# Layer 0's loads in another order with three more homes, the second half's squares and scales spread over three engines, and rope's cosine part kept in PSUM

## The chip, the cores and the metric

The kernel runs on all 8 cores of one Trainium2 chip. Cores 0 to 3 each take four prompt sequences of 256 positions, cores 4 to 7 one sample of 1024 positions each, so every core has 1024 positions of 1024 features. No core talks to another. The metric is device time in microseconds (us) of the slowest core. The kernel before takes 845.86 us, the median of 3 runs (845.28 to 846.14).

## The reference, cut to what matters

```python
h = _rms_norm(x, g_norm1) * (1.0 + sc1) + sh1       # sh, sc, ga: columns of silu(c) @ w_ada + b_ada
proj = h @ w_in
a, uv, p, r = jnp.split(proj, [2 * GROUP_W, 4 * GROUP_W, 5 * GROUP_W], axis=-1)
ya = _conformer_conv(a, ...)                         # gate, 31 taps, layer norm, silu, @ conv_pw
yb = _chunk_gmlp(uv, ...)                            # u * (ws @ v + b)
yc = _multiscale_pool(p, ...)                        # window means minus p, @ pool_w
yd, s_new = _retention(r, ...)                       # q, k of both directions are rotated (axial rope)
x = x + ga1 * (jnp.concatenate([ya, yb, yc, yd], axis=-1) @ w_out)
h = _rms_norm(x, g_norm2) * (1.0 + sc2) + sh2
gt, up = jnp.split(h @ w_ffn_in, 2, axis=-1)
x = x + ga2 * ((jax.nn.silu(gt) * up) @ w_ffn_out)
```

Two such layers follow each other, then one last RMS norm. The rotation of a query or key `z` is `z * cos + swap(z) * sin`, where `swap` exchanges two blocks of 16 features and the sign is in the sine table.

## The kernel before, in words

Features lie on the 128 partitions and positions along the free dimension. `xT` holds x as [128, 2 halves, 8 feature tiles, 512 positions] in f32, `hT` the normed and modulated h in bf16. All instructions are written out by hand, one list for each engine; semaphores (`Sig`, `Ring`) link them. An engine runs its list in order.

**Stages of a layer.** `pe_heads` makes the queries and keys: 16 units (s, h, half), with s = 0 for keys and 1 for queries, the eight units of position half 0 first. Each unit is a projection of eight matmuls (L463) into one bank of the ring `big` (3 banks). VectorE multiplies the bank by the cosine table and by the sine table into two bf16 tiles `raw` (L1147, L1148). One unit later TensorE adds the two in a bank of the ring `duo` by two matmuls, with `ident` (L470) and with the swap matrix `Pm` (L471), and ScalarE copies the sum to `QK` (L863). Then come `pe_pool_proj`, `pe_values` (L516), `pe_conv_proj`, `pe_attention`, `pe_gated`, `pe_out_proj` (L742) and `pe_ffn` (L463 again, then L777).

**Norm.** For each half ScalarE squares eight tiles of x into `sqb` (L816), VectorE adds them in pairs (L1103), TensorE sums over partitions (`pe_stats`, L452), ScalarE takes the root (`act_rs`, L825 and L828). VectorE scales x into one of four tiles `ntmp` (`dve_scale`, L1113), ScalarE adds the shift and writes `hT` (`act_shift`, L834). Half 1 of the first norm is done while the head units of half 0 run: in layer 0 at unit 3 (`H1_AT`), since x's second half arrives then; in layer 1 at unit 0.

**Modulation.** The 12 chunks `('ada', l, cc)` of w_ada give shift, scale and gate columns: `pe_mod` (L444, 32 small matmuls in a bank of `duo`), then `dve_mod_fin` (a transpose L1088 and an addition L1090). Chunks 2, 3, 0, 1 come first of all; the others are spread over the layer, where `LATE_MODS` says.

**Loads.** All weights are f32 in HBM and are cast to bf16 by the DMA. They go through `wring`, four slots of 1 MB. `_chunk_order` lists the chunks and the slot of each. GpSimd issues them one after another (`pool_load`, L1430 and L1433); before each it waits until the last reader of the slot's former chunk is done. A wait there holds everything behind it in GpSimd's list, the pooling windows (`pool_windows`, L1452 to L1469) among it. The SP queue carries x, small tables and the outputs. x's second half (L1495) is issued once the first quarter of the key weights (`head_in[0][0]`) has landed.

## Time and profile before

| what | value |
| --- | --- |
| median of 3 runs | 845.86 us |
| the profiled execution's own time | 847.41 us |
| its span, slowest core (6) | 845.8 us |
| spans of the 8 cores | 838.3 to 845.8 us |
| TensorE matmul busy | 765.5 us (90%) |
| VectorE, ScalarE, GpSimd busy | 347.1, 310.7, 113.3 us |
| q0 (GpSimd's loads), share of 16 DMA engines | 65.4% |

The profile is of one execution. A row of a timeline has start, duration, engine, line, operation and tiles, and in brackets the idle time of the engine ahead of it with what ended it. PEclk is the clock that TensorE was granted: 1.00 is 2.4 GHz and 0.50 is 1.2 GHz.

### The profile page before, as it was taken

What the parts mean: (1) busy time and instruction counts of PE and PEld (TensorE: products, weight loads), DVE (VectorE), ACT (ScalarE), POOL (GpSimd) and SP (SyncE); (2) the same over time, 40 slices, a digit from 0 to 9 for tenths busy, and PEclk for the clock granted to TensorE, in tenths of its full rate; (3) what the DMA queues carried; (4) which work ended last, traced back from release to release, by engine and by line L of the source; (5) the groups of instructions that cost most, each with busy time, mean ns of one, the idle gap of its engine ahead of it and who ended that gap; (6) DMA issues with size and microseconds to landing.
All of it is one profiled execution on the core that took longest, in us unless ns stands there. A gap on an engine that the chain in (4) does not pass through costs nothing.

```text
span 845.8 us, 14137 instructions; the slowest of 8 cores (838.3 to 845.8 us)
## 1 busy us (share of the span) xinstructions
PE 765.5 (90%) x5101; PEld 358.2 (42%) x5184; DVE 347.1 (41%) x581; ACT 310.7 (37%) x529; POOL 113.3 (13%) x152
## 2 busy tenths in 40 slices
PE   0269899789999999999999999889999999999994
PEld 0124345434444444444443444544444444444442
DVE  4337366757622222231246647675641111211144
ACT  3245355757911111131134236587831111111211
POOL 1200421310110101111130052310110000001110
PEclk9679999989999999999999999999999999999998
DMA  9996894883849987559999263685539353328893
GB/s 178 167 230 102 120 159 92 135 137 71 150 68 158 157 166 139 96 101 144 154 138 159 47 108 70 120 138 101 93 76 181 55 96 58 61 47 152 146 209 126
DMA packets 33026, 103.74 MB, mean 123 GB/s; under 512 B 2240, under 2 KB 3008, under 8 KB 32448
## 3 DMA queue, kind: packets, MB, share of 16 engines
q0 software_dynamic: 28928, 92.22, 65.4%
q1 hardware_dynamic: 4032, 10.62, 3.9%
q8 instruction: 45, 0.74, 0.4%
q14 instruction: 21, 0.17, 0.1%
HBM read 189.79 MB, written 5.24 MB: 231 GB/s over the span
## 4 chain that ended last, share of the span: by engine, by line
PE 76%; DMA 11%; DVE 4%; issue 4%; ACT 4%; POOL 1%; DVEq 0%; ACTq 0%; SPq 0%; POOLq 0%
PE ps L463 44%; PE ps L777 18%; DMA wring<-w_ada 5%; PE ps L742 4%; PE ps L516 3%; DMA wring<-w_rk 2%; DMA xT_sb<-xT 2%; PE ps L589 1%; DMA wring<-w_vv 1%; PE ps L444 1%; DVE ntmp L1113 1%; DVE xT_sb L1337 1%; PE ps L471 1%; PE ps L470 1%; ACT sqb L816 1%
## 5 line engine op out<-in xcount | busy, mean ns | idle before, releaser
L463 PE MATMUL ps<-hT,wring 128*128 128x512 bf16 x1934 | 440.6, 381 | 7.4 <-issue 2.6
L463 PEld LDWEIGHTS ps<-hT,wring 128*128 128x128 bf16 x1984 | 191.6, 98 | 238.8 <-issue 16.2
L1346 DVE TENSOR_TENSOR arena<-ps,arena 128x512 bf16<-128x512 f32 x88 | 60.8, 691 | 223.6 <-PE ps L463 220.8
L777 PE MATMUL ps<-arena,wring 128*128 128x512 bf16 x690 | 151.9, 379 | 0.7
L1042 ACT ACTIVATE arena<-ps 128x512 f32<-128x512 f32 x88 | 52.6, 598 | 231.7 <-PE ps L463 231.6
L777 PEld LDWEIGHTS ps<-arena,wring 128*128 128x128 bf16 x704 | 68.9, 98 | 83.1
L1337 DVE SCALAR_TENSOR_TENSOR xT_sb<-ps,mod,xT_sb 128x512 f32<-128x512 f32 x64 | 48.0, 750 | 129.6 <-PE ps L777 109.9
L816 ACT ACTIVATE sqb<-xT_sb 128x512 bf16<-128x512 f32 x80 | 46.6, 621 | 123.7 <-DVE xT_sb L1337 110.4
L742 PE MATMUL ps<-yTm,wring 128*128 128x512 bf16 x248 | 56.5, 379 | 2.0 <-ACT yTm L980 1.1
L444 PE MATMUL ps<-wring,silu_c 128*32 128x128 bf16 x768 | 17.2, 239 | 41.1 <-DMA wring<-w_ada 40.1
L1433 POOL DMA_DIRECT2D wring<-w_ffi x22 | 15.7, 716 | 277.6 <-PE ps L444 210.0
L834 ACT ACTIVATE hT<-ntmp,mod 128x512 bf16<-128x512 f32 x64 | 43.0, 712 | 26.1 <-DVE mod L1090 14.7
L1113 DVE SCALAR_TENSOR_TENSOR ntmp<-xT_sb,modA,rs_n 128x512 f32<-128x512 f32 x64 | 44.8, 745 | 8.8 <-ACT rs_n L828 7.4
L1433 POOL DMA_DIRECT2D wring<-w_ffo x32 | 22.9, 716 | 176.0 <-PE ps L777 98.7
L742 PEld LDWEIGHTS ps<-yTm,wring 128*128 128x128 bf16 x256 | 24.7, 98 | 31.0 <-issue 1.5
L863 ACT ACTIVATE arena<-ps 128x512 bf16<-128x512 f32 x32 | 19.1, 597 | 42.1 <-PE ps L471 42.1
L444 PEld LDWEIGHTS ps<-wring,silu_c 128*32 128x32 bf16 x768 | 12.8, 105 | 48.7 <-issue 48.5
L516 PE MATMUL ps<-wring,hT 128*128 128x512 bf16 x124 | 30.0, 390 | 3.1 <-DMA wring<-w_vv 2.8
L1147 DVE TENSOR_TENSOR arena<-ps,arena 128x512 bf16<-128x512 f32 x32 | 22.1, 689 | 22.6 <-PE ps L463 22.6
L1433 POOL DMA_DIRECT2D wring<-w_ada x24 | 17.3, 723 | 79.7 <-PE ps L463 33.4
L1277 DVE TENSOR_TENSOR arena<-ps,dmaskT 128x512 bf16<-128x512 f32 x32 | 20.6, 685 | 12.4 <-PE ps L572 12.3
L1103 DVE TENSOR_TENSOR sqb<-sqb 128x512 bf16<-128x512 bf16 x40 | 16.1, 420 | 21.1 <-ACT sqb L816 21.1
(137 smaller groups left out, 542.1 us busy)
## 6 DMA issues: line engine op xcount, KB each, us to landing
wring<-w_ada POOLq DMA_DIRECT2D x24, 1024.0 KB, 15.9
wring<-w_ffi POOLq DMA_DIRECT2D x22, 1024.0 KB, 10.1
wring<-w_ffo POOLq DMA_DIRECT2D x32, 704.0 KB, 7.8
wring<-w_dg POOLq DMA_DIRECT2D x4, 1088.0 KB, 15.7
xT_sb<-xT SPq DMA_DIRECT2D x4, 1024.0 KB, 13.6
wring<-w_wo POOLq DMA_DIRECT2D x4, 1024.0 KB, 10.4
yT<-xT_sb SPq DMA_DIRECT2D x16, 256.0 KB, 3.6
wring<-w_rk POOLq DMA_DIRECT2D x8, 256.0 KB, 15.1
```

What stands on the lines that cost most here:

```text
L444: ins = e.matmul(prow[g * 32:(g + 1) * 32, 0:128].rearrange("p (q j) -> p q j", q=4), lhsT=silu_c[:, kt, :], rhs=wv[:, kt, :, g, :], start ...
L463: ins = e.matmul(pst[:], lhsT=wv_kt(kt), rhs=hT[:, kt, HS[half]], start=(kt == 0), stop=(kt == 7))
L516: ins = e.matmul(pst[:], lhsT=hT[:, kt, c * 128:(c + 1) * 128], rhs=wv[:, kt, :], start=(kt == 0), stop=(kt == 7))
L742: ins = e.matmul(pst[:], lhsT=wv[ct // 4][:, kt, (ct % 4) * 128:(ct % 4 + 1) * 128], rhs=yT[:, kt, HS[half]], start=(kt == 0), stop=(kt == 7))
L777: ins = e.matmul(pst[:], lhsT=wv[:, j, :], rhs=act[:, j, HS[half]], start=(j == 0), stop=(j == 21))
L816: e.activation(out=sqb[:, kt, :], in_=xT[:, half, kt, :], func=AF.Square).then_inc(sq_done.mark(l, w, half, kt), 1)
L834: e.activation(out=hT[:, kt, HS[half]], in_=ntmp[:, kt % 4, :], func=AF.Identity, bias=mod_l[l][:, 24 * w + kt:24 * w + kt + 1], scale=1.0 ...
L1042: e.activation(out=sgt[:, n % 2, :], in_=big.of('G', l, j, half)[:], func=AF.Silu).then_inc(big.by_act.mark('G', l, j, half), 1)
L1113: e.scalar_tensor_tensor(out=ntmp[:, kt % 4, :], in0=xT[:, half, kt, :], scalar=modA_l[l][:, 8 * w + kt:8 * w + kt + 1], in1=rs_n[:, half, ...
L1337: e.scalar_tensor_tensor(out=xT[:, half, ct, :], in0=pst[:], scalar=mod_l[l][:, gate + ct:gate + ct + 1], in1=xT[:, half, ct, :], op0=ALU. ...
L1346: e.tensor_tensor(out=act[:, j, HS[half]], in0=big.of('Up', l, j, half)[:], in1=sgt[:, n % 2, :], op=ALU.mult).then_inc(big.by_dve.mark('U ...
L1433: e.dma_start(out=wring[:, slot_of[i], 0:n], in_=d_w[name[0]][_chunk_row(name)], max_dma_last_dim=8192).then_inc(slot_in[slot_of[i]].mark( ...
```

## The change

It has four parts.

1. **Loads of layer 0.** Three buffers that are idle early become homes for chunks: `yT` (two chunks, ada 4 and 5), `sqb` (ada 6, once the statistics of half 1 are read) and `ntmp` (ada 7, once half 1 is shifted). The pool and value weights are asked for ahead of ada 4 and 5. ada 8 to 11 and the output weights have other slots and places. Layer 1's order is the old one with slots renamed. `pe_mod` calls of layer 0 move: 4 stays at unit 14, 5 behind the pool projection, 6 into the values, 7 to attention step 3, 8 and 9 into `pe_gated`, 10 and 11 into the feed-forward (`n` = 2 and 4).
2. **x's second half** is issued once ada 1 has landed, and the small tables behind it once the last query weights have. Its squares follow ScalarE's copies of units 1 and 2, the pairs VectorE's units 2 and 3, the statistics unit 4 (layer 1: unit 1).
3. **Scales.** For half 1 of the first norm, in both layers, tiles 0, 2, 3, 5, 6 are multiplied by the root on GpSimd (`pool_scales`); the modulation's factor is then the `scale` of ScalarE's shift. VectorE keeps tiles 1, 4, 7.
4. **Rope.** VectorE writes z * sin to `raw` (now four tiles) and z * cos in place over z in the PSUM bank. TensorE adds `Pm @ raw` onto the bank; the `ident` matmul goes. Heads use the three banks of `big` and the two of `turn` in turn (`qk_ring`).

```diff
-H1_AT = (3, 0)
+STATS_AT = (4, 1)
+SCALE_DVE = ({5: 1, 6: 4, 7: 7}, {3: 1, 4: 4, 5: 7})
+SCALE_POOL = (0, 2, 3, 5, 6)
+SHIFT_AT = ({5: (0, 1, 2), 6: (3, 4, 5), 7: (6, 7)}, {3: (0, 1), 4: (2, 3), 5: (4, 5), 6: (6, 7)})
+HOME_Y, HOME_SQ, HOME_N = (4, 5), 6, 7
...
+    order += [(('rk', 0), 0), (('rq', 0), 1), (('pool', 0), 2), (('vv', 0), 3), (('ada', 0, 4), HOME_Y[0]), (('ada', 0, 5), HOME_Y[1]),
...
+        homes = [wring[:, i, :] for i in range(NSLOT)]
+        homes += [yT[:, 4 * i:4 * i + 4, :].rearrange("p a b -> p (a b)") for i in range(2)]
+        homes += [sqb.rearrange("p a b -> p (a b)"), ntmp.rearrange("p a b -> p (a b)").bitcast(BF16)]
...
+        qk_ring = [(big, big, big, turn, turn)[u % 5] for u in range(16)]
...
         def pe_rope(e, l, u):
             s, h, half = UNITS[u]
-            e.wait_ge(big.by_dve.sem, big.by_dve.at('qk', l, s, h, half))
-            ps2 = duo.take(e, 'rope', l, u)
-            e.matmul(ps2[:], lhsT=ident, rhs=raw[:, 0, u % 2, :], start=True, stop=False)
-            e.matmul(ps2[:], lhsT=Pm, rhs=raw[:, 1, u % 2, :], start=False, stop=True).then_inc(duo.full.mark('rope', l, u), 1)
+            e.wait_ge(qk_rot.sem, qk_rot.at(l, u))
+            e.matmul(qk_ring[u].of('qk', l, s, h, half)[:], lhsT=Pm, rhs=raw[:, u % 4, :], start=False, stop=True,
+                     skip_group_check=True).then_inc(rope_done.mark(l, u), 1)
...
         def act_heads(e, l):
             for u, (s, h, half) in enumerate(UNITS):
...
+                if u == STATS_AT[l]:
                     act_rs(e, l, 0, 1)
...
+                for kt in SHIFT_AT[l].get(u, ()):
+                    act_shift(e, l, 0, 1, kt)
+                e.wait_ge(rope_done.sem, rope_done.at(l, u))
...
+                e.tensor_tensor(out=raw[:, u % 4, :], in0=pst[:], in1=sinP[:, HS[half]], op=ALU.mult)
+                e.tensor_tensor(out=pst[:], in0=pst[:], in1=cosT[:, HS[half]], op=ALU.mult).then_inc(qk_rot.mark(l, u), 1)
+                if l == 0 and u in (2, 3):
+                    dve_pairs(e, 0, 0, 1, 4 * u - 8, 4 * u - 6)
+                if u in SCALE_DVE[l]:
+                    dve_scale(e, l, 0, 1, SCALE_DVE[l][u])
...
+        def pool_scales(e, l):
+
+            e.wait_ge(rs_done.sem, rs_done.at(l, 0, 1))
+            for kt in SCALE_POOL:
+                e.wait_ge(h_done.sem, h_done.at(l, 0, 1 - (kt < 4), (kt - 4) % 8))
+                e.tensor_tensor(out=ntmp[:, kt % 4, :], in0=xT[:, 1, kt, :], in1=rs_n[:, 1, :], op=ALU.mult).then_inc(
+                    n_pool.mark(l, 0, 1, kt), 1)
...
+            scales_after = {('ada', 0, 5): 0, ('vv', 1): 1}
...
-            e.wait_ge(head_in[0][0].sem, head_in[0][0].at(0))
+            e.wait_ge(*w_here(('ada', 0, FIRST_MODS[3])))
...
+            e.wait_ge(head_in[1][3].sem, head_in[1][3].at(0))
```

**GpSimd's list of layer 0**, from the large table load to the windows of the second pooling tile. Before:

```order
L1481 DMA spbf_sb<-spbf 128x2560
L1433 DMA wring<-w_ada 128x2x2048 [waits duo_full] x2
L1433 DMA wring<-w_pool 128x2048 [waits duo_full]
L1433 DMA wring<-w_vv 128x2x2048 [waits duo_full]
L1433 DMA wring<-w_conv 128x2x2048 [waits big_full]
L1433 DMA wring<-w_dg 128x4x1088 [waits big_full] x2
L1439 TENSOR_SCALAR arena<-arena,sp_sb 128x3x8 [waits big_by_act]
```

And now:

```order
L1529 DMA spbf_sb<-spbf 128x2560
L1472 DMA wring<-w_pool 128x2048 [waits duo_full]
L1472 DMA wring<-w_vv 128x2x2048 [waits duo_full]
L1472 DMA yTm<-w_ada 128x2x2048 x2
L1480 TENSOR_TENSOR ntmp<-xT_sb,rs_n 128x512 [waits rs_done,h_done]
L1480 TENSOR_TENSOR ntmp<-xT_sb,rs_n 128x512 [waits h_done] x4
L1472 DMA sqb<-w_ada 128x2x2048 [waits solo_full]
L1472 DMA wring<-w_conv 128x2x2048 [waits big_full]
L1472 DMA wring<-w_dg 128x4x1088 [waits big_full] x2
L1486 TENSOR_SCALAR arena<-arena,sp_sb 128x3x8 [waits big_by_act]
```

The pool and value loads (w_pool, w_vv) no longer stand behind ada 4 and 5, whose homes are free from the start, and five scales stand between ada 5 and ada 6.

**TensorE around the statistics of half 1 in layer 0** (L452 before, L468 now; head_in1_0 is the first quarter of the query weights). Before:

```order
L463 MATMUL ps<-hT,wring 128x512 [waits head_in0_3,big_by_dve,h_done]
L463 MATMUL ps<-hT,wring 128x512 x7
L470 MATMUL ps<-arena,spbf_sb 128x512 [waits big_by_dve,duo_by_act]
L471 MATMUL ps<-arena,spbf_sb 128x512
L452 MATMUL ps<-sqb,ones_bf 128x512 [waits solo_by_act,sq_pair]
L452 MATMUL ps<-sqb,ones_bf 128x512 [waits sq_pair] x3
L463 MATMUL ps<-hT,wring 128x512 [waits head_in1_0,big_by_dve,h_done]
L463 MATMUL ps<-hT,wring 128x512 x7
```

And now:

```order
L479 MATMUL ps<-hT,wring 128x512 [waits head_in0_3,h_done]
L479 MATMUL ps<-hT,wring 128x512 x7
L485 MATMUL ps<-arena,spbf_sb 128x512 [waits qk_rot]
L479 MATMUL ps<-hT,wring 128x512 [waits head_in1_0,h_done]
L479 MATMUL ps<-hT,wring 128x512 x7
L485 MATMUL ps<-arena,spbf_sb 128x512 [waits qk_rot]
L468 MATMUL ps<-sqb,ones_bf 128x512 [waits solo_by_act,sq_pair]
L468 MATMUL ps<-sqb,ones_bf 128x512 [waits sq_pair] x3
L479 MATMUL ps<-hT,wring 128x512 [waits head_in1_1,big_by_act,h_done]
```

The first query unit stands ahead of the statistics now, and each unit has one rope matmul instead of two.

## Rows read from the trace of the kernel before

**Rows 1.** Spans and granted clock of cores.
```profile
core 5: 845.0 us, clock 0.987
core 6: 845.8 us, clock 0.974
core 7: 838.3 us, clock 0.977
```

**Rows 2.** Waits of TensorE on core 6, whole span: total us, times, longest.
```profile
PE ps L444 <- DMA wring<-w_ada: 40.1, 6, 19.9
PE ps L452 <- DVE sqb L1103: 9.1, 5, 3.2
...
PE ps L516 <- DMA wring<-w_vv: 2.8, 1, 2.8
```

**Rows 3.** Timeline of TensorE on core 6, layer 0: start us, us.
```profile
33.02 1.04 PE L444 MATMUL ps<-wring,silu_c 128*32 128x128 bf16 x32 [4.71 <-DMA wring<-w_ada]
39.52 1.04 PE L444 MATMUL ps<-wring,silu_c 128*32 128x128 bf16 x32 [5.46 <-DMA wring<-w_ada]
...
60.22 0.58 PE L452 MATMUL ps<-sqb,ones_bf 128*128 128x512 bf16 x1 [0.45 <-DVE sqb L1103]
60.59 3.46 PE L463 MATMUL ps<-hT,wring 128*128 128x512 bf16 x8
...
73.39 0.38 PE L463 MATMUL ps<-hT,wring 128*128 128x512 bf16 x1 [0.23 <-ACT hT L834]
...
76.21 1.89 PE L463 MATMUL ps<-hT,wring 128*128 128x512 bf16 x8
...
78.37 1.89 PE L463 MATMUL ps<-hT,wring 128*128 128x512 bf16 x8
...
100.90 2.35 PE L516 MATMUL ps<-wring,hT 128*128 128x512 bf16 x6 [2.76 <-DMA wring<-w_vv]
...
157.63 0.40 PE L572 MATMUL ps<-arena 64*128 64x128 bf16 x8 [1.29 <-DVE mod_t L1088]
...
171.91 1.04 PE L444 MATMUL ps<-wring,silu_c 128*32 128x128 bf16 x32 [4.83 <-DMA wring<-w_ada]
173.29 3.19 PE L463 MATMUL ps<-hT,wring 128*128 128x512 bf16 x7 [0.33 <-issue]
```

**Rows 4.** Stretches of core 6: busy us (instructions) of each engine, PEclk, DMA share, GB/s.
```profile
56.00:58.00 2.00, 0.02 (x1) 0.00 (x0) 0.00 (x0) 0.64 (x2) 0.00 (x0) 0.50 1.03 268
...
80.00:90.00 10.00, 9.68 (x104) 4.65 (x104) 5.93 (x12) 6.34 (x19) 1.61 (x3) 1.00 0.32 54
```

**Rows 5.** Loads issued on core 6 at 41.07, 41.6 and 28.86 us: KB, us to landing.
```profile
xT_sb<-xT SPq DMA_DIRECT2D x1, 1024.0 KB, 11.4
...
xT_sb<-xT SPq DMA_DIRECT2D x1, 1024.0 KB, 15.8
...
wring<-w_rq POOLq DMA_DIRECT2D x1, 256.0 KB, 23.5
```

**Rows 6.** GpSimd on core 6: when ada 8 of layer 0 is issued.
```profile
156.90 0.71 POOL L1433 DMA_DIRECT2D wring<-w_ada  x1 [2.92 <-PE ps L444]
```

**Rows 7.** Durations on core 6: ns min/median/max of L1148, L1169, L1469.
```profile
L1148 DVE TENSOR_TENSOR arena<-ps,arena x32: 677/680/682, 45.3 to 488.1; 128x512 bf16<-128x512 f32 x32
...
L1169 DVE TENSOR_TENSOR yTm<-arena,qdec x8: 1215/1238/3371, 112.7 to 510.9; 128x1024 bf16<-128x1024 bf16 x8
...
L1469 POOL TENSOR_TENSOR arena<-arena,sp_sb x16: 238/244/1230, 109.8 to 544.4; 64x32 f32<-64x32 f32 x16
```

**Rows 8.** Groups by line on core 6: busy us, mean ns of one.
```profile
L834 ACT ACTIVATE hT<-ntmp,mod 128x512 bf16<-128x512 f32 x64 | 43.0, 712 | 26.1 <-DVE mod L1090 14.7
...
L1452 POOL TENSOR_TENSOR arena<-arena 128x1084 f32<-128x1084 f32 x4 | 8.0, 1988 | 4.4 <-DVE yTm L1195 4.1
```

**Rows 9.** TensorE's waits on core 5 from 42 to 214 us.
```profile
PE ps L444 <- DMA wring<-w_ada: 2.2, 1, 2.2
PE ps L516 <- DMA wring<-w_vv: 2.1, 1, 2.1
```

More of the change, by code:

```diff
@@ L453, in pe_stats, with pe_project @@
             ins.then_inc(solo.full.mark('stats', l, w, half), 1)
-        def pe_project(e, wv_kt, l, w, half, *key, fine=False):
-            pst = big.take(e, *key)
+        def pe_project(e, wv_kt, l, w, half, *key, fine=False, ring=big):
+            pst = ring.take(e, *key)
             if not fine:
@@ L726, in pe_gated @@
             pe_pm(e, l, 1, 1)
-            for cc in late[3:]:
-                pe_mod(e, l, cc)
+            if l == 0:
+                pe_mod(e, 0, 9)
         def pe_out_proj(e, l):
```

163 lines of the change are left out of this document (90 added, 73 removed).

## The prediction

> **What bounds the kernel now.** I read the cores first. Core 6 is the slowest with 845.8 us, core 5 takes 845.0 and core 7 only 838.3 [rows 1]; the same list with other arrival times of its loads costs 7 us more or less, so waits for loads are in the result. The page gives TensorE 90% busy: 765.5 of 845.8 us, 80 us idle. The waits say where [rows 2]: 40.1 us for modulation weights, 9.1 us for the pairs of squares, 2.8 us for the value weights. The timeline places them. The first four modulation chunks arrive one by one until 39.5 us, with the DMA engines full from the start; the change leaves that alone. Behind it TensorE stands in three places that the change touches: ahead of half 1's statistics, whose last matmul is at 60.22 us because x's second half lands late; ahead of the values at 100.9 us; and ahead of modulation chunk 8 at 171.9 us [rows 3]. After each stand the granted clock is 0.50, the lower level (1.2 GHz), for some matmuls more [rows 4]: six value matmuls take 2.35 us and seven projections 3.19 us, where eight take 1.89 at full clock [rows 3]. The DMA engines are only 0.32 busy from 80 to 90 us [rows 4]: the two late loads are late because they were issued late (a slot was not free), not because the DMA was full. From the feed-forward on TensorE is nearly full, and the change adds and takes little there.
>
> **Half 1's statistics and the ninth unit (layer 0).** x's second half is issued behind ada 1, near 39.5 us, and not at 41.1 behind the first key weights. Its two parts now take 11.4 and 15.8 us [rows 5], landing at 52.5 and 57.4; I take the same, 1.6 us earlier: 55.8. The squares have only their order changed: from landing to the last statistics matmul's end it is 60.8 - 57.4 = 3.4 us, so the statistics end at 59.2 and not 60.8. One unit more stands ahead of them. Its query weights land at 28.86 + 23.5 = 52.4 us now [rows 5]; x shares the engines earlier, so I add the same 1.6: 54.0, and the unit ends at 56.0, inside the stand. Behind the statistics come three units: the first at half clock, 3.5 us [rows 3], the other two 1.94, with 0.2 for its rope matmul: ready for the ninth unit at 66.8. It needs the eight shifted tiles of half 1. The root is done 1.4 us after the statistics, at 60.6. GpSimd takes (1988 / 1084) x 512 = 0.94 us a scale [rows 8], so its first three are done at 63.5 and do not bind. The tiles of VectorE do: tile 1 waits for unit 5's two multiplications, tile 4 for unit 6's, tile 7 for unit 7's (0.69 + 0.68 us, the latter of [rows 7]). On ScalarE eight shifts of some 0.66 (0.71 each alone, [rows 8]) and four copies of 0.6 stand in a row from 62.7 on: 7.7 us, 70.4. The last matmul of the ninth unit then ends at 70.9; before it ends at 73.8 [rows 3]. Gain 2.9 us. Bounds: the unit can't end before 66.8 + 1.9 = 68.7 (gain 5.1); if the weights' quarters come so late that each unit waits, or the pause drops the clock again, it ends at 76 (loss 2). I take the middle, since both chains are made of rows.
>
> **Rope.** The ident matmul goes: two full-clock units stand 78.37 - 76.21 = 2.16 us apart, ten matmuls at 0.216 [rows 3]. From the ninth unit on that is 8 x 0.216 = 1.7 us in layer 0, and 16 x 0.216 = 3.5 in layer 1, where TensorE hardly waits; with three scales instead of eight on VectorE there I add 0.6 for small waits, an estimate: 4.1. This holds if VectorE keeps up. No row shows it write PSUM. Its nearest row is the same product written to SBUF, 0.68 us [rows 7]; the bounds are 0.55 (a shorter one gains nothing, as it is covered) and twice that, 1.4 (0.15 over the cover below: 32 units lose 5 us). I take 0.7: the two take 1.4 us under a unit of 1.94, so nothing of it is on the path. The cover ends at 1.94 - 0.69 = 1.25. The five banks give each unit's copy four units of time, more than the three banks did.
>
> **Loads of layer 0.** Pool, values, ada 4 and 5 are asked for at 41 us. One chunk of 1 MB takes 39.52 - 33.02 = 6.5 us when the queue is alone [rows 3]. In order of the queue, with x done at 55.8 and the query weights at 59.5, and then the large table (4), pool (3), values, ada 4, ada 5: about 64, 69, 75, 81, 88 us. Their readers come at 85 (pool), 93 (values), 83 (ada 4 behind unit 14) and 92 us (ada 5). Only ada 4 is near. ada 6 waits for GpSimd's scales and is issued at 67; it lands at 94 and is read at 107. conv follows the key weights' release as before. So the stand of the values goes: 2.76 us idle and 1.05 + 0.3 at half clock [rows 3]: 4.1. ada 8 is issued at 156.90 now, behind chunk 6's read [rows 6], and TensorE stands 4.83 + 0.33 us, with 0.4 + 1.5 lost at half clock [rows 3]: 7.1 us. It now has a slot free after attention step 3, some 20 us ahead of its read, and nothing long in front of it: gone. ada 9 takes the same slot after that read; it is wanted some 12 us on and needs about 9, so a stand of up to 1 us can come back. The wait of 1.29 us for VectorE's modulation transpose in step 5 [rows 3] goes, since ada 7 moves behind a projection: 1.3. ada 10 and 11 only change place; the former is issued half way through the output projection's second half and wanted 18 us later. GpSimd's scales in layer 1 stand ahead of conv's load, which waits longer for the keys anyway: nothing.
>
> **The sum.** Core 6: 2.9 + 1.7 + 4.1 + 1.3 + 7.1 + 4.1 = 21.2 us, 824.6 of span. Core 7 has hardly any of the late-load waits and loses 15 or so: 823.5. Core 5 waits only 2.2 for ada 8 and 2.1 for the values [rows 9]; with some 2 and 1.3 at half clock its sum is 2.9 + 1.7 + 3.4 + 4.2 + 4.1 = 16.3, and its units start 1 us later: 828.7. The cores come together, and the slowest is then one like core 5: 828.5 less 1 for small waits that I can't place, 827.5. The profiled execution took 847.41 us for a span of 845.8, 1.6 more; the median of the runs is 845.86, 1.55 below that. So the span's number stands for the median too: 827 us, 2.2% faster.
>
> **A rule against it.** A VectorE instruction with two inputs in SBUF and a GpSimd instruction run side by side in layer 1: of eight L1169 the median is 1238 ns and the longest 3371, and L1469 goes from 238 to 1230 ns [rows 7]. Each can hold the other. Only three of VectorE's instructions beside the new scales have two SBUF inputs (its own scales). If each loses 2.1 us (3371 - 1238) in both layers, layer 0's ninth unit comes up to 6 us later and layer 1's up to 4. The Trainium skill, SBUF — State Buffer, "Who interferes with whom", says that such a pair contends for a shared read interface, and that the one that comes later blocks until the other is finished. By that rule the trace agrees, and a loss per meeting is at most one GpSimd scale.
>
> **The rivals.**
> 1. The forecast: late-load waits go, the ninth unit is a little earlier. 822 to 832 us, chance 0.64.
> 2. The front of layer 0 turns worse: query weights held up by x, then a pause at half clock ahead of the ninth unit, then ada 4 too late by 2. For it: by the sum above the queue is full until 88 us. Against: x is issued only 1.6 us earlier. It gives 2.9 + 2 + 2 = 7 back: 834. Chance 0.14.
> 3. GpSimd's and VectorE's scales hold each other as above: up to 10 us back, likelier 5 (layer 1 has slack of two units): 832 to 837. Chance 0.08.
> 4. Better than the sum: ScalarE's row does not bind, all cores gain like core 6: 827 - 6 = 819 to 822. Chance 0.10.
> 5. Slower than before: VectorE's product into PSUM is slow. Of the 18.9 us, 7 hang on the matmul that goes, so 12 are left for a period P of 32 units to eat: 32 x (P - 2.16) over 12 means P over 2.54, and the product into PSUM over 1.85 us, against 0.68. Then 850. Chance 0.04.
>
> That the loads do not move as said is excluded, since the list of GpSimd shows them moved.
>
> **How the numbers follow.** The likeliest case gives 827. The range 819 to 836 holds cases 1 and 4 and most of 2 and 3. A difference of 0.2% (1.7 us) is about what a measurement of this kernel can tell from none. Cases 1 to 4 are all faster but for a thin edge of 2 and 3: faster 0.95, same 0.01, slower 0.04.
>
> **What would show it.** In the profile after, TensorE has no wait for w_vv in layer 0, and its waits for w_ada fall from 40.1 to about 34.5. The last statistics matmul of half 1 lies near 58.6; the ninth projection ends near 71. VectorE's product into PSUM lasts under 1.25 us, head units of layer 1 stand 1.94 apart. GpSimd's scales last about 0.95. The feed-forward of layer 0 starts on core 6 some 17 us earlier than now. The cores' spans lie within 5 us. The prediction is wrong if a new wait of TensorE on a load, on `n_pool` or on `qk_rot` takes more than 3 us.

## The result and the profile after

The changed kernel takes 840.56 us, the median of 9 runs (838.4 to 844.7); the kernel before takes 846.15 beside it (9 runs, 845.28 to 847.65). The ratio is 0.9934, 95% interval 0.9921 to 0.9947: 0.7% faster. Forecast were 827 us and a range of 819 to 836. The sign is right, the size is under a third of the forecast (5.6 us of 18.9), and the time lies outside the range. Now and then an execution of either kernel is 2 to 16% longer at a lower granted clock on one die or both; times and ratios leave these out.

The spans of the cores after (the profiled execution took 840.25 us):

```profile
core 1: 838.7 us, clock 0.988
core 2: 829.8 us, clock 0.993
...
core 5: 830.7 us, clock 0.982
core 6: 830.5 us, clock 0.982
core 7: 837.8 us, clock 0.987
```

Cores 5 and 6, which decided before [rows 1], are each some 15 us shorter. Cores 1 (838.5 us before) and 7 are not shorter, and they decide now. That is not what the change does to a core. In the 48 executions of the kernel before that ran beside the experiments, of the pairs 0 and 1, 2 and 3, 4 and 5, 6 and 7, one core was over 4 us longer than its neighbour in 189 of 192 cases, now the one and now the other; of the changed kernel in 28 of 36. In the two profiled executions core 6 happened to be the longer of its pair before and the shorter after, and core 7 the other way round. Compared with their like, the longer four went from 845.5 to 837.8 us on the mean (cores 0, 3, 5, 6 before and 1, 3, 4, 7 after) and the shorter four from 839.3 to 831.3. Both gain 8 us, where 16 to 21 were forecast for cores 5 and 6. What makes one core of a pair the longer one stays open.

The next table cuts a core's timeline at the same instructions in both kernels (first copy of unit 0, of unit 8, of the values, of the taps, first residual of the output projection, and so on); numbers are lengths in us, worked out from the start times. The last columns are the means of the longer four.

```
stage                                   core 6: before  after     core 1: before  after     longer four: before  after
up to the first head copy                        47.0   45.8               46.3   45.5                    47.3   46.1
units 0 to 7, half 1's norm                      29.5   25.6               29.7   26.1                    29.4   26.6
units 8 to 15, pool projection                   27.7   21.8               24.2   21.8                    26.7   21.8
values, and convolution projections              33.8   34.1               33.5   34.1                    33.7   34.1
attention and gated part, layer 0                47.6   45.4               45.0   51.4                    46.5   49.2
output projection, feed-forward, layer 0        270.3  270.0              270.4  271.5                   271.0  270.7
heads and pool projection, layer 1               41.0   37.7               41.0   37.8                    41.0   37.7
attention and gated part, layer 1                42.7   43.7               42.1   44.2                    43.6   45.2
```

Ahead of layer 0's attention the longer four gain 8.5 us, and layer 1's heads give 3.3 more. They give back 2.7 us in layer 0's attention, where the wait for ada 8 should have gone, and 1.6 in layer 1's. Core 1, one of the shorter before and of the longer now, shows it best. The rows of the stage on core 1, TensorE alone; a row has start us, us, engine, line, tiles, and in brackets the idle time ahead with what ended it:

```profile
134.31 1.29 PE L608 MATMUL ps<-arena,wring 128*32 128x256 bf16 x38
136.98 1.07 PE L608 MATMUL ps<-arena,wring 128*32 128x256 bf16 x30 [1.38 <-issue]
...
140.89 0.29 PE L460 MATMUL ps<-ntmp,silu_c 128*32 128x128 bf16 x7
145.32 0.56 PE L460 MATMUL ps<-ntmp,silu_c 128*32 128x128 bf16 x25 [4.14 <-issue]
145.81 3.45 PE L479 MATMUL ps<-hT,wring 128*128 128x512 bf16 x8
...
533.54 0.51 PE L608 MATMUL ps<-arena,wring 128*32 128x256 bf16 x9
536.38 0.85 PE L608 MATMUL ps<-arena,wring 128*32 128x256 bf16 x23 [2.33 <-issue]
```

TensorE stops in the middle of a row of like matmuls, with 7 of 32 done, and no semaphore holds it: "issue" is time in which it waits for nothing that the profile shows. The eight projections behind it take 3.45 us instead of 1.89, as the granted clock falls to its lower level. What is left for the engine to wait for is its own instructions; the experiments test that. In the stretch of that stand, the DMA section of core 1 (queue, kind: packets, MB, share of 16 engines; then the load issued in it) has one packet of 16 KB on the queue that brings them:

```profile
q0 software_dynamic: 144, 0.53, 89.3%
q8 instruction: 1, 0.02, 1.4%
...
wring<-w_ada POOLq DMA_DIRECT2D x1, 1024.0 KB, 10.9
```

The core has 44 such packets for some 11,400 instructions of TensorE, weight loads and waits counted, so one brings about 256, and the two stands above lie 257 instructions apart (1,979 and 2,236 issued). The packet in this stand starts at 142.97 us, 1.8 us into it, when 2,235 instructions have been issued and no more are. In the kernel before the packet ahead of the same end started at 146.62 us, with 2,216 issued, and the stand at 2,236 was 1.1 us. In both TensorE goes on 1.3 to 1.4 us after the packet's end: the later it starts, the longer the stand. The Trainium skill, Runtime: NRT & Kernel Launch, "Instruction fetch mechanics", says that each engine's sequencer refills its instruction memory by its own DMA queue in blocks of 16 KiB, 256 instructions, while it runs the block before, and that this is mostly hidden. The trace agrees on the block and shows 4.14 us that were not hidden.

Stretches of core 1 after (busy us of the engines, PEclk, DMA share, GB/s):

```profile
126.00:134.00 8.00, 7.87 (x176) 4.87 (x174) 2.97 (x8) 4.48 (x6) 0.37 (x2) 1.00 0.91 127
134.00:142.00 8.00, 5.80 (x171) 4.30 (x170) 5.10 (x7) 2.90 (x3) 5.59 (x8) 1.00 0.97 135
142.00:150.00 8.00, 4.68 (x53) 2.06 (x53) 2.98 (x4) 1.54 (x3) 0.63 (x1) 0.79 0.96 138
150.00:160.00 10.00, 9.05 (x104) 4.45 (x99) 6.94 (x11) 8.90 (x16) 0.00 (x0) 1.00 0.08 14
```

And before, where the loads came later:

```profile
120.00:130.00 10.00, 10.00 (x78) 4.34 (x77) 5.29 (x12) 6.77 (x14) 0.00 (x0) 1.00 0.38 63
130.00:140.00 10.00, 9.87 (x208) 5.87 (x207) 4.98 (x12) 4.99 (x8) 0.72 (x2) 1.00 0.79 160
140.00:150.00 10.00, 8.90 (x195) 5.82 (x196) 7.38 (x9) 5.90 (x8) 7.25 (x8) 1.00 0.64 108
150.00:160.00 10.00, 9.16 (x157) 4.92 (x157) 7.56 (x15) 7.20 (x12) 1.43 (x2) 1.00 0.95 159
```

The DMA engines are over 0.9 busy while TensorE runs the taps, its densest stretch of short instructions (171 matmuls and 170 weight loads in 8 us, with a stand among them), and nearly idle (0.08) from 150 to 160 us. Before they were 0.38, 0.79 and 0.64 busy there and 0.95 behind it. So two theories: the loads in flight hold the instruction packets up (traffic), or the change has shifted the block ends onto bad instructions (place).

### The profile page after: what moved, and what is told of

Read it like the earlier page. It is cut to its first block, busy times and chain, and to the rows that moved or that the text cites. A ratio compares the mean times of both kernels' runs of the same rounds, so it can differ in the third digit from the quotient of the medians.

```text
span 838.7 us, 14161 instructions; the slowest of 8 cores (829.8 to 838.7 us)
## 1 busy us (share of the span) xinstructions
PE 768.7 (92%) x5152; PEld 355.2 (42%) x5152; DVE 343.7 (41%) x571; ACT 311.4 (37%) x529; POOL 129.7 (15%) x162
## 4 chain that ended last, share of the span: by engine, by line
PE 81%; DMA 7%; issue 4%; DVE 3%; ACT 3%; POOL 0%; DVEq 0%; ACTq 0%; SPq 0%; POOLq 0%
PE ps L479 47%; PE ps L800 18%; DMA wring<-w_ada 5%; PE ps L763 4%; PE ps L533 3%; PE ps L608 2%; DMA xT_sb<-xT 2%; PE ps L460 1%; DVE ntmp L1137 1%; DVE xT_sb L1369 1%; PE ps L631 1%; PE ps L485 1%; PE ps L468 1%; PE ps L591 1%; ACT sqb L839 1%
## 5 line engine op out<-in xcount | busy, mean ns | idle before, releaser
L479 PE MATMUL ps<-hT,wring 128*128 128x512 bf16 x1984 | 447.5, 382 | 8.5 <-ACT hT L859 2.8
L763 PE MATMUL ps<-yTm,wring 128*128 128x512 bf16 x256 | 59.7, 388 | 0.9 <-DVE ntmp L1263 0.9
L460 PE MATMUL ps<-wring,silu_c 128*32 128x128 bf16 x640 | 14.8, 243 | 36.8 <-DMA wring<-w_ada 35.2
L859 ACT ACTIVATE hT<-ntmp,mod 128x512 bf16<-128x512 f32 x54 | 36.7, 713 | 27.4 <-DVE mod L1114 14.1
L1137 DVE SCALAR_TENSOR_TENSOR ntmp<-xT_sb,modA,rs_n 128x512 f32<-128x512 f32 x54 | 40.8, 796 | 5.6 <-ACT rs_n L851 4.2
L1472 POOL DMA_DIRECT2D wring<-w_ada x20 | 14.5, 727 | 98.8 <-PE ps L763 32.3
L460 PEld LDWEIGHTS ps<-wring,silu_c 128*32 128x32 bf16 x640 | 11.0, 107 | 43.6 <-issue 43.3
```

The source lines that it names most:

```text
L460: ins = e.matmul(prow[g * 32:(g + 1) * 32, 0:128].rearrange("p (q j) -> p q j", q=4), lhsT=silu_c[:, kt, :], rhs=wv[:, kt, :, g, :], start ...
L479: ins = e.matmul(pst[:], lhsT=wv_kt(kt), rhs=hT[:, kt, HS[half]], start=(kt == 0), stop=(kt == 7))
L763: ins = e.matmul(pst[:], lhsT=wv[ct // 4][:, kt, (ct % 4) * 128:(ct % 4 + 1) * 128], rhs=yT[:, kt, HS[half]], start=(kt == 0), stop=(kt == 7))
L859: e.activation(out=hT[:, kt, HS[half]], in_=ntmp[:, kt % 4, :], func=AF.Identity, bias=mod_l[l][:, 24 * w + kt:24 * w + kt + 1], scale=mod ...
L1137: e.scalar_tensor_tensor(out=ntmp[:, kt % 4, :], in0=xT[:, half, kt, :], scalar=modA_l[l][:, 8 * w + kt:8 * w + kt + 1], in1=rs_n[:, half, ...
L1472: e.dma_start(out=homes[slot_of[i]][:, 0:n], in_=d_w[name[0]][_chunk_row(name)], max_dma_last_dim=8192).then_inc(slot_in[slot_of[i]].mark( ...
```

## The experiments

All 18 experiments, in the order in which they ran. Each ratio is to the kernel before, executed beside that kernel (its medians are 846.0 to 847.5 us), so kernels of different groups (e1 to e4, e5 to e8, e9 to e12, e13 to e16, e17 and e18) compare by their ratios. "Stands" is TensorE's idle time, in pieces over 0.3 us, that ended in "issue", from 100 to 185 us (layer 0) and from 490 to 575 us (layer 1), as the mean over the eight cores and the largest of one core.

| kernel | time, us | ratio to before (interval) | stands layer 0: mean, max | layer 1: mean, max |
| --- | --- | --- | --- | --- |
| before | 846.15 | 1 | 1.6, 2.6 | 0.3, 0.9 |
| changed | 840.56 | 0.9934 (0.9921 to 0.9947) | 4.2, 5.5 | 1.8, 3.7 |
| e1 chunk 7 early | 840.43 | 0.9925 (0.9895 to 0.9954) | 3.8, 5.2 | 1.7, 3.5 |
| e2 small wo | 837.26 | 0.9887 (0.9857 to 0.9917) | 0.1, 0.4 | 2.6, 4.0 |
| e3 quiet taps | 836.02 | 0.9866 (0.9845 to 0.9887) | 0.2, 0.3 | 3.2, 5.2 |
| e4 rope part alone | 846.76 | 0.9991 (0.9971 to 1.0011) | 0.2, 1.2 | 2.8, 3.8 |
| e5 e3 + 96 places | 835.43 | 0.9878 (0.9861 to 0.9894) | 0.3, 0.7 | 0.9, 2.5 |
| e6 e3, small layer 1 | 835.91 | 0.9878 (0.9860 to 0.9895) | 0.2, 0.3 | 0.8, 1.6 |
| e7 e3, VectorE scales | 838.93 | 0.9915 (0.9899 to 0.9931) | 0.2, 0.5 | 3.8, 5.5 |
| e8 e3, layer 1 later | 842.76 | 0.9971 (0.9950 to 0.9991) | 0.2, 0.5 | 1.1, 2.2 |
| e9 changed, old rope | 844.06 | 0.9976 (0.9960 to 0.9991) | 3.6, 4.6 | 0.5, 2.2 |
| e10 homes | 841.31 | 0.9942 (0.9923 to 0.9961) | 2.4, 4.0 | 2.9, 3.4 |
| e11 e10 + 96 places | 834.08 | 0.9863 (0.9841 to 0.9885) | 1.1, 2.3 | 0.3, 1.6 |
| e12 changed again | 839.23 | 0.9920 (0.9902 to 0.9938) | 3.8, 5.2 | 2.1, 3.7 |
| e13 changed + 96 | 839.00 | 0.9913 (0.9897 to 0.9929) | 4.3, 6.5 | 0.1, 0.6 |
| e14 changed + 192 | 834.93 | 0.9873 (0.9853 to 0.9893) | 2.3, 3.9 | 1.2, 1.7 |
| e15 e10 + 48 | 837.58 | 0.9894 (0.9881 to 0.9907) | 2.3, 3.0 | 0.6, 1.4 |
| e16 e10 + 160 | 834.45 | 0.9860 (0.9845 to 0.9875) | 0.1, 0.5 | 1.4, 2.2 |
| e17 mixed + 48 | 834.26 | 0.9847 (0.9834 to 0.9860) | 0.2, 0.3 | 0.8, 1.4 |
| e18 mixed + 96 | 832.40 | 0.9826 (0.9813 to 0.9839) | 0.2, 0.6 | 0.1, 0.6 |

### Layer 0: is it the chunk that was moved, or the traffic? (e1, e2, e3)

e1 reads chunk 7 two attention steps earlier.

```diff
@@ attention step 1
+ if l == 0: pe_mod(e, 0, 7)
@@ behind the last taps of step 3
- if l == 0: pe_mod(e, 0, 7)
```

> The changed kernel with one edit: layer 0's modulation chunk 7 is read in attention step 1, behind the phases, and not in step 3 right behind the taps. Theory F (instruction fetch): the changed kernel's new stands of TensorE in layer 0's attention (1.4 us within L608 and 4.1 us within L460, both with nothing waited for) come from instructions of TensorE that are used up faster than 16 KB blocks of them arrive, while the loads keep the DMA engines over 0.9 busy; chunk 7 brings 64 short instructions into the stretch with the most of them. Moved out, the stand within L460 goes; one of under 2 us is left at the same place in the instruction count. The time falls by 2 to 5 us against the changed kernel (ratio to the kernel before 0.988 to 0.991). Rival D (data): the stand is a late landing of chunk 7's own weights, which the profile shows wrongly; then with the read 10 us earlier TensorE stands longer there, 5 us or more, with w_ada named, and the time is that of the changed kernel or more (0.993 to 0.998).

The 4 us stand within chunk 7's product is gone, and a stand of 2.62 us within the taps (L608) has come in its place, at 144.81 us on core 1. The time is the changed kernel's, not the 2 to 5 us less that were expected. What stands there is not chunk 7 but whatever comes at that point of the instruction stream.

e2 cuts the two loads of layer 0's output weights to 512 of 4,096 columns, which leaves seven eighths of these weights, and so part of layer 0's output projection, out.

> The changed kernel with layer 0's two output-weight loads cut to 512 of their 4096 columns, so that nothing but chunk 7 and 8 is in flight in attention steps 1 to 3; the rest of the output weights is whatever lay there (part of the computation is left out: the output projection of layer 0). TensorE's list is untouched. Theory F: the fetch blocks of TensorE are then served at once; both unexplained stands of layer 0 shrink to under 1 us each, the half-clock matmuls behind them go, and the time falls by 4 to 8 us against the changed kernel (ratio 0.983 to 0.989). Rival P (pace): the fetch is slow by itself, whatever the loads do, and only the instruction density counts; then the stands stay at 1.4 and 2 to 4 us and the time changes by under 1.5 us.

Both stands of layer 0 go on all cores, with the same instructions at the same places: traffic is a cause. The ratio falls by 0.5%, or 4 us. The wait for chunk 9 stays (2.7 us on core 1, 2.5 in the changed kernel). e3 removes both with all work done, by another order of the loads:

```diff
-  ('gu',0) ('ada',0,7) ('wo',0,0) ('wo',0,1) [windows] ('ada',0,8) ('ada',0,9)
+  ('gu',0) ('ada',0,7) [windows] ('ada',0,8) ('ada',0,9) ('wo',0,0) ('wo',0,1)
```

> The changed kernel with another order and other slots for layer 0's later loads: chunk 8, chunk 9 and both output weights are issued behind the pooling windows of attention step 3 (chunk 8 to slot 0, chunk 9 to slot 1, output weights to slots 2 and 0), none between the value weights' reader and that point but the gated weights and chunk 7. Layer 1 is the kernel before's order. Theory F: the stretch of the taps has less traffic, so both unexplained stands shrink to under 1.5 us together; chunk 9 no longer waits for chunk 8's reader, so TensorE's wait of 2.5 us for w_ada ahead of the output projection goes with its half clock. 6 to 12 us less than the changed kernel (ratio 0.979 to 0.986). Rival P: only the wait for chunk 9 goes, 2 to 4 us less (0.988 to 0.991).

Layer 0's attention shrinks from 44.1 to 51.4 us (over the cores) to 41.2 to 44.1, and TensorE's waits on core 1 from 100 to 185 us are now these:

```profile
PE ps L763 <- DMA wring<-w_wo: 2.2, 1, 2.2
PE ps L640 <- DVE arena L1256: 1.6, 1, 1.6
PE ps L651 <- ACT arena L976: 0.8, 1, 0.8
```

In the stretch of the taps the DMA engines are now 0.23 and 0.01 busy, and the same row of instructions passes without a stand:

```profile
126.00:134.00 8.00, 7.94 (x170) 4.73 (x172) 2.98 (x6) 3.73 (x5) 0.00 (x0) 1.00 0.23 79
134.00:142.00 8.00, 7.86 (x240) 5.96 (x229) 6.83 (x12) 3.85 (x4) 3.80 (x2) 1.00 0.01 2
```

The ratio is 0.7% under the changed kernel's, a little less than expected (0.979 to 0.986). In layer 1, where nothing was changed but names of slots, the stands stay.

### Layer 1: the place (e4, e5, e6, e8)

e4 puts the rope part alone into the kernel before. It takes the 32 `ident` matmuls, with their weight loads and waits 96 instructions, out of TensorE's stream.

> The kernel before with the rope part of the change alone: cosine product written into the PSUM bank, one rope matmul a unit, five banks. My sum: 32 matmuls of 0.216 us and small waits, of which 8 lie ahead of half 1's statistics in layer 0 where TensorE waits for x anyway: 5 to 6 us less than the kernel before (ratio 0.993 to 0.994). If the whole gain of the changed kernel is this part, the two have one time. Rival: what layer 0 gains is lost again in waits for loads (values, chunk 8) that stay where they are, since these arrive when they arrive: 3.5 to 4 us (0.995 to 0.996).

Layer 1's heads fall from 41.0 to 38.6 us, 2.4 us where 16 matmuls of 0.216 are 3.5, and the time does not move, though 5 to 6 us less were expected. The mean of all cores' spans does move, from 840.5 to 837.7 us, but the slowest core doesn't. On every core a stand of 0.4 to 2.6 us comes in the taps of layer 1, where there is none before; core 1:

```profile
533.10 0.51 PE L595 MATMUL ps<-arena,wring 128*32 128x256 bf16 x9
536.23 0.85 PE L595 MATMUL ps<-arena,wring 128*32 128x256 bf16 x23 [2.62 <-issue]
```

It stands behind the ninth matmul of the same row as in the changed kernel's rows above, and in e3: 7,867 instructions issued in all three. Layer 1's taps begin at instruction 7,252 in the kernel before and at 7,156 in these three. e5 gives e3 the 96 places back, at TensorE's start, where it has nothing to do yet:

```diff
+ for _ in range(48):
+     e.matmul(ps[7][:, 0:32], lhsT=ones_bf[:], rhs=ones_bf[:, 0:32], start=True, stop=True)
  pe_mod(e, 0, FIRST_MODS[0])
```

> The kernel of e3 with 48 one-tile matmuls of 32 columns (96 instructions with their weight loads) at TensorE's very start, where it waits for the first loads anyway. Every later instruction of TensorE so stands 96 places further along, and in layer 1 where it stood in the kernel before. Theory A (TensorE's instructions come in blocks of 256; the block's end that falls between the two densest stretches of the taps is what stops it, as the chain of stands at 7356, 7612 and 7867 instructions issued suggests, the same in the changed kernel, e3 and e4 and absent before): the stands of 1.5 to 3.4 us within the taps of layer 1 go or fall under 0.8 us on all cores, nothing comes in layer 0 above 1 us, span and time 1.5 to 3 us under e3's 836.0, about 833.5. Rival B (it is the loads in flight alone that decide in layer 1, as in layer 0): the stands stay at 1.5 to 3.4 us, somewhere within 10 us of the old place, and the time at 836.

> The kernel of e3 with three loads of layer 1 cut to 512 of their 4,096 columns: the output gate's weights and modulation parts 7 and 8, those in flight during the taps of layer 1. Their products, and so the output, are partly left out. Rival B (traffic decides): the stands within the taps of layer 1 go or fall under 0.8 us on every core, time about 833. Theory A taken strictly (only the place in the count decides): they stay at 1.5 to 3.4 us and the time at 836. If the stand needs both, this kernel and the padded one lose it.

> The kernel of e3 with one entry moved: in layer 1 GpSimd does the first pooling windows ahead of the load of modulation part 8, not behind it, so that this load and the output weights behind it start later. Rival B: fewer loads in flight in the taps of layer 1, the stands there fall from 1.5 to 3.4 us to under 1.5 us, and as part 8's product is asked for 15 us later, no or a small wait on it (under 1.5 us): 834 to 836. Theory A: the stand stays, since the output gate's weights and part 7 are still in flight, and the later load adds a wait of 1 to 4 us on part 8: 836 to 839.

e5: the stands in the taps go (mean 3.2 to 0.9 us; cores 5 and 7 keep one of 2.5 us at L646, another line). e6 cuts the gated weights and chunks 7 and 8 of layer 1 to an eighth, and so leaves a part of their products out; it loses the stands as well (0.8). So a long stand in the taps needs both: loads in flight, and a block's end in a dense stretch. Neither gains in time, where 2 to 3 us were expected. Five cores of e5 come to 825 to 829 us, but some others now wait up to 3.1 us for chunk 9, and the slowest decides. e8 shows the price of loads that come late: the stands fall to 1.1 us, and core 1 waits 8.4 us for chunks 8 and 9 instead, twice what the worse of the two expectations had.

```profile
PE ps L460 <- DMA wring<-w_ada: 8.4, 2, 5.9
PE ps L563 <- issue: 1.1, 1, 1.1
```

### What the parts are worth (e7, e9)

e7 is e3 with all scales of half 1 on VectorE (`SCALE_POOL = ()`, three, three and two a unit in layer 0, two a unit in layer 1).

> The kernel of e3 with GpSimd's five products per layer of the second half given back to VectorE (three in unit 5, three in unit 6, two in unit 7 of layer 0; two in each of units 3 to 6 of layer 1). Prices that part of the change alone. Theory C (the part is worth little, GpSimd's 1.26 us for a product being slower than VectorE's 0.74): waits of the second half's first projections on ScalarE's last shifts stay at 2 to 5 us in layer 0, time within 1 us of e3's 836.0. Rival D (VectorE is full there, two rope products of 0.69 us and a scale or more each 2.2 us unit): five more scales of 0.74 us are 3.7 us on it in layer 0 and as much in layer 1, of which 2 to 4 us reach TensorE in layer 0 and 0 to 3 in layer 1: 839 to 842.

It costs 0.5% (2.9 us between the medians): 1.3 us in layer 1's heads, on every core (39.0 for 37.7), and 1.1 in units 0 to 7 of layer 0 (27.1 for 26.0, means over the cores). The time lies at the edge of what rival D gives (839 to 842), and theory C falls; the scales on GpSimd are worth their place.

e9 is the changed kernel with the rope part taken back.

> The changed kernel with its rope part alone taken back: both rope products go to SBUF again and TensorE adds the cosine part by an identity matmul; the loads and the split scales stay as changed. With e4, which has the rope part alone, it splits the change in two. Theory A (what a part frees is given back where TensorE waits for its own instructions, and where these waits stand depends on the count of instructions ahead): this kernel's instruction count in layer 1 is again the kernel before's, so the stands within the taps of layer 1 are gone (under 0.8 us on all cores) while layer 1's heads are 3 us longer; layer 0 keeps its stands. Time 840 to 843, so that the rope part is worth 0 to 2 us here as in e4, not the 5.8 us of its terms. Rival S (the parts simply add, e4's 0 and the loads' all the rest): 840.5, with the stands in layer 1 staying at 1.2 to 2.6 us.

844.06: the rope part is worth 4.8 us beside e12, the changed kernel executed beside it, though alone (e4) it was worth nothing that can be measured. Both expectations missed. The parts don't add. A likely reason is that each part also moves the block ends of all that follows: in e9 layer 1 has nearly no stand, in e4 2.8 us.

### Place alone, loads as they are (e10 to e16)

e10 removes the waits for chunks 7 to 9 by putting 7 and 8 of both layers in `sqb` and `ntmp`, issued ahead of the taps. It also multiplies them elsewhere, chunk 7 in attention step 1, 8 in step 3 and 9 in the middle of the gated part. Layer 0's loads (name:home):

```diff
- ('gu',0):3 ('ada',0,7):N  ('wo',0,0):0 ('wo',0,1):1 [windows] ('ada',0,8):2 ('ada',0,9):2
+ ('ada',0,7):SQ ('gu',0):3 ('ada',0,8):N [windows] ('ada',0,9):0 ('wo',0,0):1 ('wo',0,1):2
```

> The changed kernel with the loads of modulation parts 7 and 8 in both layers put in the squares' buffer and the scales' buffer and issued well ahead of the taps, the four ring slots so freed one load earlier for part 9 and the output weights, and the first pooling windows of each layer ahead of these. Parts 7, 8 and 9 are multiplied in attention step 1, step 3 and the middle of the gated stage. Theory A plus F (in the taps both the traffic and the place in the instruction count decide): fewer loads are in flight in the taps of both layers, so the stands there fall to under 1 us, and the waits for modulation parts and output weights of e3 (0.7 to 2.2 us in layer 0, 0.7 to 3.8 us in layer 1) go: 829 to 833. Rival E (the loads' total rate is the limit from 100 to 170 us, whatever their order): the waits come back at another load (value weights, tap weights or output weights) with 2 to 4 us in each layer: 835 to 840.

> The kernel of e10 with the 96 instructions of e5 at TensorE's start. Theory A plus F: if e10 has a stand left in the taps, this one has it at another place or not at all; where the loads are really out of the taps the two kernels are within 1 us of each other. Rival: a difference of 2 us or more with the same loads would say that place alone still decides.

e10: no wait for a load is left in the attention of either layer, and yet 841.3 us, where 829 to 833 were expected. All cores have a stand at the same place in both layers; core 1:

```profile
129.92 0.48 PE L460 MATMUL ps<-sqb,silu_c 128*32 128x128 bf16 x20
132.74 0.35 PE L460 MATMUL ps<-sqb,silu_c 128*32 128x128 bf16 x12 [2.34 <-issue]
133.13 3.38 PE L479 MATMUL ps<-hT,wring 128*128 128x512 bf16 x8
...
518.86 0.63 PE L563 MATMUL ps<-arena,spbf_sb 128*32 128x256 bf16 x7
521.98 0.85 PE L563 MATMUL ps<-arena,spbf_sb 128*32 128x256 bf16 x9 [2.50 <-issue]
```

e11 differs by the 96 instructions at the start alone, and takes 7.2 us less. Four cores keep a stand of 2 us in layer 0. The same product on core 1:

```profile
130.43 0.66 PE L460 MATMUL ps<-sqb,silu_c 128*32 128x128 bf16 x32
131.02 1.90 PE L479 MATMUL ps<-hT,wring 128*128 128x512 bf16 x8
```

The eight projections take 1.90 us here and 3.38 behind e10's stand. This is about half of the gain: in the two stretches of the table the stands fall from 5.3 to 1.4 us on the mean core, and the time at the lower clock (PEclk 0.50) from 9.8 to 1.3 us. TensorE is busy in nearly all of it and loses half.

The changed kernel was run again beside them (e12), and then with 96 and 192 places more and nothing else touched (e13, e14); e15 and e16 are e10 with 48 and 160.

> The changed kernel once more, on the same chip as e9 to e11, to compare with them directly: 840.5, stands of 1.2 to 4.2 us in layer 0's attention and of 1.2 to 2.6 us in layer 1's taps on the same cores or others. If the stands move to other cores from one execution to the next while their places in the instruction count stay, the core is chance and the place is not.

> The changed kernel with nothing but 48 matmuls of 32 columns (96 instructions) at TensorE's start, so that all that follows stands 96 places further in its instruction stream; no load, no order and no other engine's work is touched. Theory P (what the early loads give back is decided by where the ends of the 256-instruction blocks fall against the dense stretches of layer 0's and layer 1's attention, as 841.3 against 834.1 for e10 and e11 says): the stand of 3 to 4 us at part 7 and its half-speed matmuls in layer 0, and the stands of 1.0 to 2.6 us in layer 1's taps, go or move to where they cost under 1.5 us; time 834 to 837. Rival F (in the changed kernel the loads in flight decide, wherever the blocks end): stands of the same total somewhere else in the taps, time 839 to 842.

> As e13 with 192 instructions ahead. Theory P: the time depends on the place and not on the number added, so it may lie anywhere from 833 to 843, and the stands are found where a block's end falls in a dense stretch; a time outside e13's by more than 2 us supports P. Rival F: 839 to 842, as e13.

> The kernel of e10 with 48 instructions ahead of the rest. Theory P: between e10 (0 ahead, 841.3) and e11 (96 ahead, 834.1) the block's end falls 48 places before part 7's product, inside the taps: stands of 1 to 3 us there, time 835 to 840. Rival G (e11's gain came from the extra matmuls' effect on something else, such as TensorE's clock or the first loads): this kernel gains as e11 does, 833 to 835.

> The kernel of e10 with 160 instructions ahead. Theory P: the ends fall 64 places later in the stream's blocks than in e11; the total of the stands in both layers sets the time, 832 to 841. With e10, e11 and e15 it says how wide the range is that place alone spans in one kernel. Rival G: 833 to 835.

In e12 the stands are at the same instructions (1,979 and 2,236 issued on core 1) as in the first execution, on partly other cores. e13 loses layer 1's stands (0.1 us) and has layer 0's at other lines, just as long: 839.0. e14 has both shorter: 834.93, 5 us under the changed kernel by the ratios (interval 0.9853 to 0.9893, against 0.9921 to 0.9947) by nothing but dummy matmuls in front. On core 1 its stands in layer 0 are at two other lines:

```profile
PE ps L479 <- issue: 2.3, 1, 2.3
PE ps L631 <- issue: 1.5, 1, 1.5
```

e10, e15, e11 and e16 make one series, 0, 48, 96 and 160 places: 841.3, 837.6, 834.1, 834.5. So in one and the same kernel the place spans 7 us. The dummies themselves are not what helps: with 48 and with 96 places the ratios differ by 0.3% (2.6 us, just clear of their intervals), and the stage up to the first head copy is 46.4 to 46.7 us in all four (means over the cores). e13 by itself missed what the theory of place said (834 to 837) and sits at the edge of the rival's 839 to 842, as layer 0's stand only changed its line; that e14 is 4 us under e13 with the same loads is what the rival can't give.

### Both put right (e17, e18)

e17 and e18 have layer 0's loads as e3, layer 1's as e10, and 48 or 96 places.

> Layer 0's order of loads from e3 (parts 8 and 9 and the output weights behind the pooling windows), layer 1's from e10 (part 7 in the squares' buffer, part 8 in the scales' buffer), and 48 instructions ahead at TensorE's start, the place at which e15 had nearly no stand in layer 1. Theory P plus F: no stand over 1 us in either layer on any core, layer 0's attention 41 to 44 us as in e3, layer 1's 41.8 to 42.3 us as in e15; spans 823 to 831, time 829 to 833, the fastest of all. Rival E (the loads' total rate sets the end whatever the order): 834 to 836 again, with the waits moved to first weights, output weights or feed-forward weights.

> The kernel of e17 with 96 instructions ahead. Theory P: layer 0 as e17, since with the loads out of its taps no place mattered in e3 and e5; in layer 1 stands of 0.5 to 1.1 us as in e11; within 0 to 3 us above e17, so 830 to 835. Rival E: the same as e17 within 0.5 us, at 834 to 836.

e18 is the fastest of all: 832.4 us, ratio 0.9826 (0.9813 to 0.9839), 1.1% under the changed kernel's, its output complete. No core has a stand over 0.6 us in either layer, and the cores lie close:

```profile
core 5: 825.3 us, clock 0.994
core 6: 830.1 us, clock 0.990
core 7: 830.2 us, clock 0.990
```

Of e17 and e18 I had the order wrong. In layer 1 e17's stands (0.8 us, at most 1.4) are about e15's (0.6, at most 1.4), though e15 had seemed the best place there. The larger difference is in layer 0's attention, 43.3 us in e17 and 41.7 in e18 (means), without a stand over 0.3 us in e17: on seven of its eight cores the granted clock is 0.50 for some 3 us near 150 us, on none in e18. Why it falls there with 48 places and not with 96 stays open. Of the 5 us from e18 to the forecast of 827 a part is waits for loads still: on core 7 2.3 us for the query weights, 1.5 for the key weights, 1.3 for the output weights.

## Why the prediction was wrong, step by step

- **Half 1's statistics and the ninth unit** (2.9 us on core 6): better. The first unit behind the statistics was put at half clock (3.5 us) and takes 1.89. The last statistics matmul ends at 57.75 us and not 59.2, the ninth unit's at 69.2 and not 70.9; before it was 73.8 [rows 3]. On core 6 nothing is at half clock there any more. New waits for the key and query weights, up to 2.96 us (core 0), lie ahead of the statistics.

```profile
57.37 0.38 PE L468 MATMUL ps<-sqb,ones_bf 128*128 128x512 bf16 x1 [0.58 <-DVE sqb L1127]
...
68.78 0.38 PE L479 MATMUL ps<-hT,wring 128*128 128x512 bf16 x1 [0.24 <-ACT hT L859]
```

- **Rope and the values' wait, layer 0** (1.7 + 4.1): right, 5.9 us, and no wait for w_vv is left.
- **Rope, layer 1** (4.1): too large. The heads are 3.3 us shorter, and of these some 2.4 are the rope matmul's (e4; 2.3 between e9 and e12) and the rest the scales' (e7: 1.3). VectorE's product into PSUM takes 0.69 us, as chosen (0.7). On core 6 (instruction, count: ns min/median/max, first to last start):

```profile
L1174 DVE TENSOR_TENSOR ps<-ps,arena x32: 681/689/690, 44.5 to 472.1; 128x512 f32<-128x512 f32 x32
...
L1480 POOL TENSOR_TENSOR ntmp<-xT_sb,rs_n x10: 1253/1262/1716, 59.4 to 451.6; 128x512 f32<-128x512 f32 x10
...
L1137 DVE SCALAR_TENSOR_TENSOR ntmp<-xT_sb,modA,rs_n x54: 734/744/1784, 27.4 to 601.8; 128x512 f32<-128x512 f32 x54
```

- **GpSimd's scale** was sized by the elements of the windows' additions [rows 8], 0.94 us; it takes 1.26, a third more. It does not bind: the five end at 66.5, ahead of ScalarE's last shifts. The rule against the change holds in kind: VectorE's scale beside them goes from 744 to at most 1784 ns, less than one GpSimd scale more, and e7, which has no such meeting, is slower and not faster.
- **The wait for chunk 8 and the transpose's in step 5** (7.1 + 1.3 on core 6, 4.2 on core 5): this is the step that failed. Both waits went as said, but the stage became 2.7 us longer on the longer four, and on core 1 6.4 us. The step asked only whether the chunk would be there in time ("nothing long in front of it: gone"). It did not ask what the earlier loads would run beside: gu, chunk 7 and both output weights now fall in the taps, and TensorE's instruction packets come through the same DMA engines. The price was 4.2 us of stands on the mean core, where before there were 1.6, which I had not looked at (core 1: 5.5 for 1.1). The second part is chunk 9. A wait of up to 1 us was allowed; it is 0.9 to 2.5 us, so core 1's wait of 2.7 us for chunk 8 has come back as one of 2.5 for chunk 9. The lower clock costs core 1 4.1 us in this stage for 1.7 before, 1.7 of it behind the stand and 2.4 behind the wait for chunk 9.
- **Layer 1's attention** had no term, since nothing in it is changed. It gave 1.4 us back on the mean core. The instructions and loads are those of before but for the slots, and 96 places (e5, against e3) or smaller loads (e6) take most of its stands away.
- **From one core to the slowest.** "The cores come together", within 5 us, is wrong: they lie 8.9 apart. Core 6 was forecast at 824.6 and is at 830.5, core 5 at 828.7 and is at 830.7, but core 7 at 823.5 and is at 837.8. That 5 and 6 come near their forecast is in part chance: they were the shorter of their pairs this time. Core 7's "15 or so" had no sum. Without late-load waits its terms are 2.9 + 1.7 + 4.1 = 8.7, and it did have a wait for ada 8, 2.65 us, more than core 5's 2.2. The like of core 5, whose sum was to give the time, are the longer four: of its 16.3 us, 8.0 were forecast ahead of the attention (8.5 measured), 4.2 in it (2.7 lost) and 4.1 in layer 1 (3.3, and 1.6 lost in its attention).
- **The rivals**: of 2 (front of layer 0 worse) only the waits for query weights came, and the front is shorter all the same; 3 (scales hold each other) cost nothing that can be seen; 4 happened only up to unit 8. None had the mechanism that decided. The last sentence of the prediction, where a new wait over 3 us makes it wrong, names loads and semaphores only, and none of these came to 3 us.
- **The other signs**: the waits for w_ada on core 6 fell to 36.8 us and not to 34.5, and the feed-forward of layer 0 starts 13 us earlier there and not 17. Head units of layer 1 stand 1.94 us apart, as said.

## What to carry to other kernels

A load that is issued earlier is not free when nobody waits for it: look at what it runs beside, and where TensorE issues short instructions densely (here some 470 in 8 us when nothing holds it, e3), keep large loads out of that stretch. When a change adds or removes instructions on TensorE and the time answers in a stage that was not changed, look for idle times that end in "issue" in the middle of a row of like matmuls, and try the same kernel with some dozens of dummy matmuls at the start before you judge the change; here that alone moved the time by 5 to 7 us. Before a core is compared between two executions, see whether it has the same part in both: here the longer core of a pair changes. Judge an edit by its stage lengths first, and by the kernel's time only with the block ends in mind.

## What the hardware did that I had not expected

- TensorE's instructions come as packets of 16 KB on a DMA queue of their own, one for 256 instructions, 0.9 to 2.1 us each on core 1. With the DMA engines over 0.9 busy TensorE stood up to 4.1 us at a block's end. With the loads cut or moved (e2, e3) it did not stand at the same ends for more than 0.3 us. The packet of a long stand starts when TensorE is at the block's end or past it (142.97 us in the stand from 141.18 to 145.32).
- Which cores stand changes from one execution of the changed kernel to the next (e12); the instruction at which they stand does not.
- Of two neighbouring cores one is over 4 us longer in nearly every execution of the kernel before, and it is not always the same one.
- Whether these packets queue behind the loads' packets on an engine, or wait in memory, no run tells apart. Nor was it tried how full the DMA engines may be before a stand appears; before, at 0.79 from 130 to 140 us, core 1 had none.
